# An encoder layer on eight cores: the mLSTM's numerators and the next item's scores in one visit, in two PSUM banks by parity, with one bank for attention's outputs

**Profile.** The page is one execution under the profiler, slowest core; times in us unless marked ns, Lnnn a source line. Parts: engine busy times, 40 slices in busy tenths (PEclk is TensorE's granted clock), DMA queues, the critical chain, the costliest instruction groups (busy, mean ns, idle before and its releaser), DMA issues.

```text
span 2600.9 us, 45351 instructions; the slowest of 8 cores (2583.3 to 2600.9 us)
## 1 busy us (share of the span) xinstructions
PE 2426.1 (93%) x14870; PEld 1018.1 (39%) x14870; DVE 1061.5 (41%) x1957; ACT 1368.9 (53%) x1739; POOL 483.1 (19%) x754
## 2 busy tenths in 40 slices
PE   3899999899999999999999968999999999999996
PEld 1344444322333333333333323444444444444443
DVE  1665665211254555555554321424242424242422
ACT  1345544799988989989999931112121212121210
POOL 1232332111233333333322210001010101010100
PEclk7999999999999999999999989999999999999998
DMA  9543331413554544454331065252525252526251
GB/s 183 107 102 81 95 94 41 114 38 59 83 100 85 88 73 93 66 72 112 75 65 47 26 129 172 89 164 95 170 91 170 92 172 88 174 87 174 87 149 41
DMA packets 153475, 262.87 MB, mean 101 GB/s; under 512 B 32480, under 2 KB 66528, under 8 KB 152032
## 3 DMA queue, kind: packets, MB, share of 16 engines
q1 hardware_dynamic: 135296, 205.30, 29.3%
q0 software_dynamic: 17952, 54.67, 11.9%
HBM read 251.21 MB, written 58.11 MB: 119 GB/s over the span
## 4 chain that ended last, share of the span: by engine, by line
PE 72%; ACT 13%; issue 5%; DMA 4%; DVE 4%; SPq 1%; POOL 0%; ACTq 0%; DVEq 0%; POOLq 0%
PE psall L1379 12%; PE psall L1403 11%; PE psall L1409 11%; ACT s_PT L1060 11%; PE psall L906 7%; PE psall L924 6%; PE psall L367 5%; PE psall L1358 4%; PE psall L936 3%; PE psall L385 2%; PE psall L374 2%; PE psall L398 2%; DMA s_win<-w_in 2%; DMA s_convb<-convbT 1%; PE psall L403 1%
## 5 line engine op out<-in xcount | busy, mean ns | idle before, releaser
L1060 ACT ACTIVATE s_PT<-psall 128x1024 bf16<-128x1024 f32 x1024 | 956.4, 1055 | 58.1 <-PE psall L906 50.8
L906 PE MATMUL psall<-s_q_t,s_KT 64*128 64x512 bf16 x2048 | 403.4, 387 | 30.2 <-ACT s_PT L1060 20.8
L1455 ACT ACTIVATE s_sg<-psall 128x512 f32<-128x512 f32 x176 | 104.9, 596 | 478.5 <-PE psall L1403 478.5
L1403 PE MATMUL psall<-s_KT,s_wgt 128*128 128x512 bf16 x1408 | 336.0, 382 | 10.4 <-DMA s_wgt<-wg_s 7.8
L1409 PE MATMUL psall<-s_KT,s_wut 128*128 128x512 bf16 x1408 | 333.2, 379 | 0.0
L924 PE MATMUL psall<-s_PT,s_Vaug 128*64 128x512 bf16 x2048 | 322.0, 395 | 0.1
L1524 DVE TENSOR_TENSOR s_hid<-s_sg,psall 128x512 bf16<-128x512 f32 x176 | 120.9, 687 | 465.1 <-PE psall L1409 458.7
L1379 PE MATMUL psall<-s_wdT,s_hid 128*128 128x512 bf16 x1408 | 309.8, 379 | 0.9 <-DVE s_hid L1524 0.9
L906 PEld LDWEIGHTS psall<-s_q_t,s_KT 64*128 64x128 bf16 x2048 | 111.2, 93 | 329.7 <-issue 294.5
L1403 PEld LDWEIGHTS psall<-s_KT,s_wgt 128*128 128x128 bf16 x1408 | 138.2, 98 | 178.7 <-issue 14.5
L936 PE MATMUL psall<-s_PT,s_ones_b 128*32 128x512 bf16 x2048 | 205.6, 392 | 0.0
(11 more groups left out here) (172 smaller groups left out, 2554.1 us busy)
## 6 DMA issues: line engine op xcount, KB each, us to landing
s_wgt<-wg_s SPq DMA_DIRECT2D x176, 256.0 KB, 2.7
s_wut<-wu_s SPq DMA_DIRECT2D x176, 256.0 KB, 2.7
s_xt<-x SPq DMA_DIRECT2D x64, 512.0 KB, 7.7
s_xt<-w_ada POOLq DMA_DIRECT2D x32, 256.0 KB, 6.0
s_rb<-rec_s SPq DMA_DIRECT2D x64, 128.0 KB
s_QK<-qk_s SPq DMA_DIRECT2D x32, 256.0 KB, 8.1
s_mb<-mix_s SPq DMA_DIRECT2D x8, 1024.0 KB, 6.6
out<-s_Osb POOLq DMA_DIRECT2D x16, 512.0 KB, 3.0
```

The lines of the kernel that those rows point to most:

```text
L906: mm = pe.matmul(ps[2 * sl + e][:, :], KT[hp:hp + 64, kt * 128:(kt + 1) * 128], q_t[qb % 2][hp:hp + 64, pr, :], start=True, stop=True)
L1060: act.activation(out=PT[g % 6][:], in_=psall[:, sl * 1024:(sl + 1) * 1024], func=AF.Exp, scale=0.125).then_inc(act_exp, 1)
L1403: mm = pe.matmul(bg[:, :], wgt[n % 4][:, k * 128:(k + 1) * 128], h2T[:, k, :], start=(k == 0), stop=(k == 7))
L1455: act.activation(out=sg[n % 2][:], in_=ps[2 * (j % 2)][:, :], func=AF.Silu).then_inc(act_sg, 1)
```

**Old kernel.**

| what | value |
|---|---|
| time, median of 3 runs | 2602.78 us (2601.46 to 2605.53) |
| the profiled execution's own time | 2602.5 us |
| its span, slowest core (core 7) | 2600.9 us |
| spans of the 8 cores | 2583.3 to 2600.9 us |
| PE, ACT, DVE, POOL busy over the span | 93%, 53%, 41%, 19% |
| granted TensorE clock, the 8 cores | 0.976 to 0.984 |
| ACT busy, 600 to 700 us | 96.09 us of 100 |
| ACT busy, 900 to 1000 us | 85.83 us of 100 |
| ACT busy, 1300 to 1400 us | 98.56 us of 100 |

**Task.**

```python
def reference(x, c, ...):
    for l in range(DEPTH):
        mod = cond @ w_ada[l] + b_ada[l]
        sh1, sc1, g1, sh2, sc2, g2 = jnp.split(mod, 6, axis=-1)
        h = modulate(rms_norm(x, norm_mix_g[l]), sh1, sc1)
        proj = h @ w_in[l]
        q_a, k_a, v_a, qk_m, v_m, o_m, gates = jnp.split(proj, splits, axis=-1)
        y_attn = axial_gqa_attention(q_a, k_a, v_a, q_norm_g[l], k_norm_g[l], tables)
        y_mem = bidirectional_mlstm(qk_m, v_m, o_m, gates, conv_w[l], conv_b[l], gate_b[l], mlstm_norm_g[l])
        mix = jnp.concatenate([y_attn, y_mem], axis=-1) @ w_out[l]
        x = x + g1[:, None, :] * mix
        h = modulate(rms_norm(x, norm_ffn_g[l]), sh2, sc2)
        ffn = (jax.nn.silu(h @ w_gate[l]) * (h @ w_up[l])) @ w_down[l]
        x = x + g2[:, None, :] * ffn
    return rms_norm(x, final_norm_g)

# attention, for each block of queries (8 query heads in 2 groups, head dimension 64)
s = jnp.einsum('bkgqd,bksd->bkgqs', q_blk, kt).astype(jnp.float32) * scale
p = jax.nn.softmax(s, axis=-1).astype(vt.dtype)
return jnp.einsum('bkgqs,bksd->bkgqd', p, vt)

# mLSTM, one chunk of one of 4 heads (head dimension 128), run forwards and backwards
s = jnp.einsum('bhtd,bhsd->bhts', qc, kc) * p
num = w_inter[..., None] * jnp.einsum('bhvd,bhtd->bhtv', C, qc) + jnp.einsum('bhts,bhsv->bhtv', s, vc)
den = w_inter * jnp.einsum('bhd,bhtd->bht', n, qc) + jnp.sum(s, axis=-1)
h = num / jnp.maximum(jnp.abs(den), jnp.exp(-m_t))[..., None]
C = decay[..., None, None] * C + jnp.einsum('bhs,bhsv,bhsd->bhvd', w, vc, kc)
```

**Modification.** The first visit of item I now also computes the numerators of item I-1 (visit "both"), the second visit does nothing for the mLSTM ("none"), and the third stays. One more "both" closes the last item. Item I uses bank 7 or bank 5 by its parity, and a third visit uses the bank of item I-1. Attention's outputs keep bank 4 alone, so that the first product of an output block waits until VectorE has copied the block before; VectorE copies this block ahead of the denominators. A "both" waits for the reads of two items ago, or for the third visit where there was one. Banks of the first output projections are shifted to fit.

```diff
--- before.py
+++ after.py
@@ -651,8 +651,9 @@
                 mb_in, g1_in, fng_in, x5_in = sem("mb_in"), sem("g1_in"), sem("fng_in"), sems("x5_in", 2)
                 pe_den = sem("pe_den")
                 FP = 495
-                FB, FBb = ps[7], psb[7]
+                FBs, FBbs = (ps[7], ps[5]), (psb[7], psb[5])
                 NS, T0, NI = 512, 4, 160
+
 
 
 
@@ -675,12 +676,14 @@
                 def fill_at(T):
                     t = T - T0
                     if t < 3 * NI:
-                        return ("first", "second", "third")[t % 3], t // 3
-                    return "third", NI + t - 3 * NI
+                        return ("both", "none", "third")[t % 3], t // 3
+                    if t == 3 * NI:
+                        return "both", NI
+                    return "third", NI + t - 3 * NI - 1
 
                 def fin_item(T):
                     kind, I = fill_at(T)
-                    return I if kind == "first" or I >= NI else None
+                    return I if (kind == "third") == (I >= NI) and kind != "none" else None
 
                 def of_item(I):
                     w, i = I // 32, I % 32
@@ -816,15 +819,15 @@
                         if T < T0:
                             continue
                         kind, I = fill_at(T)
-                        if kind == "first" and I % 8 == 4:
+                        if kind == "both" and I % 8 == 4:
                             G = (I + 12) // 8
                             if G < 16:
                                 load_bw(G)
                             if 4 <= G < 20:
                                 load_out(G - 4)
-                        if (kind == "first" or I >= NI) and I % 8 == 1 and 4 <= I // 8 < 20:
+                        if fin_item(T) is not None and I % 8 == 1 and 4 <= I // 8 < 20:
                             load_sig(I // 8 - 4)
-                        if (kind == "first" or I >= NI) and I % 8 == 7 and 0 <= (I - 15) // 8 - 4 < 16:
+                        if fin_item(T) is not None and I % 8 == 7 and 0 <= (I - 15) // 8 - 4 < 16:
                             store_y4((I - 15) // 8 - 4)
                     gather_den(31)
 
@@ -874,7 +877,7 @@
                         if T % 8 == 5 and 48 <= T // 8 < 52:
                             load_wo(T // 8 - 48)
                         kind, I = fill_at(T)
-                        if kind == "first":
+                        if kind == "both" and I < NI:
                             states(I)
                         if kind == "third" and 1 <= I % 8 <= 4 and third.get(I // 8 * 8, ("", 0))[0] == "ada_row" and I // 8 + 2 < 12:
                             load_wa(I // 8 + 2, I % 8 - 1)
@@ -914,14 +917,12 @@
                         if T == 0:
                             pe.wait_ge(act_fm, 12 * NB)
                             pe.wait_ge(pool_kv, 2 * NT)
-                        if T == 16:
-                            pe.wait_ge(act_gate, 6)
-                        if T % 16 == 0 and o >= 2:
-                            pe.wait_ge(dve_osb, o - 1)
+                        if T % 16 == 0 and o >= 1:
+                            pe.wait_ge(dve_osb, o)
                         for g in (2 * T, 2 * T + 1):
                             kt = g % 32
                             for e in range(2):
-                                mm = pe.matmul(ps[4 + o % 2][64 * e:64 * e + 64, :], Vaug[:, kt, e, :], PT[g % 6][:, e * 512:(e + 1) * 512], start=(kt == 0), stop=(kt == 31))
+                                mm = pe.matmul(ps[4][64 * e:64 * e + 64, :], Vaug[:, kt, e, :], PT[g % 6][:, e * 512:(e + 1) * 512], start=(kt == 0), stop=(kt == 31))
                         mm.then_inc(pe_PV, 1)
 
 
@@ -939,7 +940,13 @@
                     def first_step(I):
                         w, i, out, fw, bw = of_item(I)
                         og, G, ci = I // 8 - 4, I // 8, i % 8
-                        wait_item_read(I - 1)
+                        FB = FBs[I % 2]
+                        if I - 1 in third:
+                            wait_item_read(I - 1)
+                        else:
+                            wait_second_read(I - 2)
+                        if I == 1:
+                            pe.wait_ge(act_gate, 6)
                         if ci == 0:
                             if bw:
                                 pe.wait_ge(dve_kt, kt_place[("kt_b", G)] + 1)
@@ -982,7 +990,11 @@
                         if I not in third:
                             return
                         kind, n = third[I]
-                        wait_second_read(I)
+                        FB, FBb = FBs[(I - 1) % 2], FBbs[(I - 1) % 2]
+                        if I <= NI:
+                            wait_second_read(I - 1)
+                        else:
+                            wait_item_read(I - 2)
                         if I < 0:
                             pe.wait_ge(act_gate, 5)
                             pe.wait_ge(dve_gate, 2)
@@ -1009,16 +1021,13 @@
                             pe_ada_col(n, FB)
 
 
-
                     def first_proj(m):
                         hf_, k = m // 8, m % 8
                         if m == 0:
                             pe.wait_ge(wo_in, 64)
                             pe.wait_ge(mb_in, 16)
                             pe.wait_ge(dve_y4, 16)
-                        if m == 8:
-                            pe.wait_ge(dve_osb, 31)
-                        mm = pe.matmul(ps[7 - 3 * hf_][:, :], mb[:, k, 0:128], wo[:, k, hf_ * 512:(hf_ + 1) * 512], start=(k == 0), stop=(k == 7))
+                        mm = pe.matmul(ps[7 - 2 * hf_][:, :], mb[:, k, 0:128], wo[:, k, hf_ * 512:(hf_ + 1) * 512], start=(k == 0), stop=(k == 7))
                         if k == 7:
                             mm.then_inc(pe_o, 1)
 
@@ -1042,11 +1051,12 @@
                         count(T)
                         if T >= T0 - 1:
                             kind, I = fill_at(T)
-                            if kind == "first":
-                                first_step(I)
-                            elif kind == "second":
-                                second_step(I)
-                            else:
+                            if kind == "both":
+                                if I:
+                                    second_step(I - 1)
+                                if I < NI:
+                                    first_step(I)
+                            elif kind == "third":
                                 third_step(I)
                         if FP <= T < FP + 16:
                             first_proj(T - FP)
@@ -1089,16 +1099,17 @@
                                           in1=GT[:, :, 8 * d:8 * d + 4], op=ALU.add).then_inc(dve_gate, 1)
 
                     def out_copies(o):
-                        dve.wait_ge(pe_den, 16 * (o + 1))
+                        dve.wait_ge(pe_PV, 16 * (o + 1))
                         if o >= 2:
                             dve.wait_ge(pool_yst, o - 1)
                             dve.wait_ge(den_w, 64 * (o - 1))
+                        dve.tensor_copy(Osb[o % 2][:], ps[4][:, :]).then_inc(dve_osb, 1)
+                        dve.wait_ge(pe_den, 16 * (o + 1))
                         dve.tensor_copy(dsb[o % 2][:], ps[6][:, :]).then_inc(dve_dsb, 1)
-                        dve.wait_ge(pe_PV, 16 * (o + 1))
-                        dve.tensor_copy(Osb[o % 2][:], ps[4 + o % 2][:, :]).then_inc(dve_osb, 1)
 
                     def first_step(I):
                         w, i, out, fw, bw = of_item(I)
+                        FB = FBs[I % 2]
                         if out or bw:
                             dve.wait_ge(pe_p1, I + 1)
                         if out:
@@ -1133,12 +1144,13 @@
                         if I >= 32:
                             n = I - 32
                             dve.wait_ge(pe_num, n + 1)
-                            dve.tensor_copy(Hraw[(I // 8) % 2][:, n % 8].rearrange("p d v -> p (d v)"), FB[:, 0:258]).then_inc(dve_raw, 1)
+                            dve.tensor_copy(Hraw[(I // 8) % 2][:, n % 8].rearrange("p d v -> p (d v)"), FBs[I % 2][:, 0:258]).then_inc(dve_raw, 1)
 
                     def third_step(I):
                         if I not in third:
                             return
                         kind, n = third[I]
+                        FB, FBb = FBs[(I - 1) % 2], FBbs[(I - 1) % 2]
                         if kind == "kt_b":
                             j, c0 = n // 4, 8 * (3 - n % 4)
                             dve.wait_ge(pe_kt, kt_place[(kind, n)] + 1)
@@ -1347,13 +1360,13 @@
                                 bank = 7 - hf_
                                 pe.wait_ge(dve_r1, 3 * (tt - 1) + hf_ + 1)
                             else:
-                                bank = (7, 4)[hf_] if tt == 2 else (6, 5)[hf_]
+                                bank = (7, 5)[hf_] if tt == 2 else (4, 6)[hf_]
                                 if tt >= 2:
```

(6 more changed lines are left out.)

**Outcome.** New time over old: 0.9935, so faster.

The changed kernel took 2586.99 us (median of 6 runs, 2584.69 to 2588.96) against 2604.69 us for the kernel before in the same rounds; the ratio is 0.9935, with a 95% interval from 0.9921 to 0.9948. That is some 17 us less: a gain of 0.65%, small, but with an interval clear of 1. The forecast was 2586 us.

The account below looks back on a forecast made before the run. The prediction took ScalarE's exponentials to set the pace, with at most part of 57.2 us idle time to win. It summed 16 + 4 - 3 = 17 us won, giving 2586 us, between 2574 and 2598.

Parts of the forecast that it names:

- ScalarE's 57.2 us of idle time: In the loop of 512 visits ScalarE idles 57.2 us, 50.2 waiting for attention scores; at most part of it can be won.
- TensorE's waits of 19.5 us in three groups: TensorE waits in mLSTM visits for VectorE to empty bank 7: 10.6 + 4.7 + 4.2 us, of which 16 us counted as won.
- VectorE's backlog: A 1.22 us finishing operation comes ahead of VectorE's 0.42 us numerator copy, so the adaLN row starts 2.29 us late.
- 4 us for other small delays: Other small delays of VectorE in the loop now find slack: 4 us won.
- 3 us lost to the single bank: At 32 ends of an output block the next product waits for a 0.68 us copy, felt only when VectorE is late.
- The merged visit is no longer than scores ready ahead can bridge: The merged visit takes longer on TensorE, but scores ready ahead bridge it; no loss counted.
- The strongest way to lose: ScalarE starved 0.2 us in 128 items, bank 0.7 us in 32 blocks: 48 us lost against 20 won, 2631 us; slower 0.06.

**Why the prediction was right.**

**The main cause.** The gain is the wait of TensorE for VectorE's copy of the mLSTM's numerators ahead of six adaLN rows (a row is eight products that share a PSUM bank with the mLSTM). Before, TensorE stood there 10.6 us in all, up to 2.3 us at a time; in the changed kernel it doesn't stand there at all, and the six blocks of 16 visits that hold these rows went from 208.1 to 192.4 us. That is 15.7 of the 16.3 us by which the loop's blocks got shorter. The wait goes because a third visit now uses the bank of the item before, whose numerators were computed two visits earlier. With the two banks by parity but the visits not merged the six blocks took 192.1 us as well, and with one bank for attention's outputs and nothing else changed 206.2 us; so the banks by parity are what wins, neither the merged visit nor the single output bank.

**What can be won is part of ScalarE's 57.2 us of idle time.** Right. The exponentials set the pace; their idle time fell to 33.3 us over the same stretch.

**TensorE's waits of 19.5 us in three groups, 16 of them worth something.** The size is right, the composition isn't. The adaLN rows' waits of 10.6 us were worth 15.7 us. A wait there costs about its length, because ScalarE has no scores ready to bridge it and a row brings none for another 1.89 us: where the clock held, the blocks were 1.6 to 2.5 us longer than in the changed kernel for waits of 1.1 to 2.3 us (on one core 0.8 us for 1.1). The rest has two sources. Behind the 2.3 us waits the granted clock often fell: it was 0.83 in the stretch from 840 to 850 us, with part of the time at 1.2 instead of 2.4 GHz, and the eight products took 3.52 us instead of 1.89. In one block, with the same wait of 2.3 us on seven cores, the clock fell on two of them, and their block took 35.7 us against 34.1 on the other five: the fall costs 1.6 us. It came in two of the six blocks on nearly all cores. And 1.9 us came with the single output bank and the new order of VectorE's copies, which left the 10.6 us of waits as they were. As an estimate, 10.6 us of waits, twice 1.6 us of clock and 1.9 us of copies make the 15.7 us. The Trainium skill says, on its page "TensorE: Matmul & The Clock Gate", section "What's actually happening", that the clock has just these two states and drops to half after idleness; this trace agrees, with the fall right behind 2.30 us of waiting, though the same wait didn't bring it on every core.

The waits ahead of numerators, which I counted almost in full, brought nothing that shows: with unmerged visits some of them remained (4.5 us, 8 times, and 2.8 us, 6 times, in a second execution), and the other 23 blocks were no slower for it, 698.5 us against 700.6 with merged visits. Whether they cost nothing or merging costs as much as it saves there, no run tells apart. And 2.5 of the transposes' 4.2 us were a single wait near 1130 us, in the two blocks that vary from execution to execution.

**VectorE's backlog is the cause.** Right in part. When seven eighths of the long finishing operations were left out of 15 of the kernel before's 16 groups, the adaLN rows' waits fell from 10.6 to 5.9 us and the time to 0.997 (0.9957 to 0.9983), some 8 us, where I had expected 10 to 15; 6.5 us of it lie in the six blocks. Of the 5.9 us, 2.3 stand behind the group that wasn't shortened. The rest of the backlog is the chain of short operations. One of them, on 16 columns, took 1.35 us beside a GpSimd operation of 1.28 us that began 0.02 us later, while its neighbour on 16 columns took 0.25 us. The Trainium skill, page "SBUF — State Buffer", section "SBUF: two separate sides", says that an operation of VectorE with two inputs in SBUF and one of GpSimd that reads SBUF can't run at the same time and that one blocks the other; the trace agrees in the duration, but two starts 0.02 us apart don't show which of them held the port.

**4 us for other small delays.** The size is about right, the cause is another part of the change. VectorE now copies attention's outputs before it waits for the counting; with one output bank and this order alone, the waits ahead of transposes were gone, the 23 blocks without such a row (and without the two near 1100 us) took 698.8 instead of 702.5 us, and the kernel 0.997 (0.9956 to 0.9984) of the time before. I had put those waits down to the two banks. That the order and not the bank brings this is argued; the order wasn't run by itself.

**3 us lost to the single bank.** Too high: nothing was lost that shows. The copy of 0.68 us hid in nearly every block, with one wait of 0.5 us in the changed kernel.

**The merged visit is no longer than scores ready ahead can bridge.** Nearly right. It costs 1.8 to 2.1 us, 1.4 of them in one wait for the last group's finishing. The scores ready ahead do bridge the rest, with more waits of TensorE for ScalarE in the visits left empty (27.4 us against 14.9 us unmerged), which cost nothing that shows, as ScalarE sets the pace. The strongest way to lose, 48 us by a ScalarE starved in each item and a bank waited for in each block, did not come about: ScalarE's idle time for want of scores fell from 50.2 to 24.6 us, and the bank was waited for once, 0.5 us.

**What I did not see.** Two blocks near 1100 us took 67.8 us before and 69.1 and 63.7 us in two executions of the changed kernel. With the gate vectors sent in runs of 32 bytes in place of 4, they took 61.5 us. These 0 to 8 us are part of every time measured with the small elements, and that makes the agreement of 2586.99 us with 2586 us closer than the sum behind it deserves, partly by luck: 15.7 us won at the adaLN rows, 3.7 in the other blocks with the new order of the copies, 1.8 lost there by merging, and 1.3 lost near 1100 us make 16.3 us, where I had added 16 and 4 and taken off 3.

Open is how the small elements stop TensorE. Two of its pauses there, 3.2 and 1.8 us, have no releaser in the trace, and what the engine lacked in them was not tried.

**What to carry to other kernels.**

Where many small tasks share one PSUM bank, don't ask only how long the reads of it take, but what stands ahead of them in VectorE's queue: a second bank that makes each task depend on a read one or two visits older won nearly all of this change, even though VectorE's work stayed the same. Price a wait by what comes with it. It costs about its length where the pacing engine has nothing ready and what follows makes nothing for it. It costs more where TensorE's clock falls behind it: here 3.6 us instead of 2.0 for the same 2.3 us. And cut the loop into blocks by a repeated instruction and compare block by block and core by core: it finds 2 us in blocks that the total, with an interval of 7 us or more, can't show.

**What the runs showed of the hardware.**

Sending two vectors of 4 KB in elements of 4 bytes went together with pauses of TensorE that have no releaser (1.8 and 3.2 us on core 7, 8.7 us on core 0), a granted clock of 0.78 in the 10 us around the second of core 7's, and a loss of up to 8 us in the median core; in runs of 32 bytes it left ScalarE busy 59.3 of 60 us on every core. A wait of 2.3 us ahead of the same eight products left the clock at its full level on five cores (products of 1.89 us) and came with a fall on two (3.52 and 3.55 us, 0.83 in 10 us). Apart from such places the executions repeat strikingly well: of 31 blocks of about 31 us, 28 agreed within 0.1 us between two executions of the changed kernel.
